# A DRAM copy issued later, and half a projection block moved ahead of a row chunk, in a hybrid decoder step

## What was changed

The copy of the repeated bias rows (DRAM to DRAM, 1728 KB) is issued later on GpSimd's queue: no longer after the gathers of the paged keys and the load of the window keys, but after the index keys have been sent out. And the first half of late block 1 (one tile) is streamed and multiplied before row chunk 1 instead of behind it, with the norm sum 1 in it; the query sum 1 and the norm sums 2 and 3 go into its second half.

```diff
--- before.py
+++ after.py
@@ -115,7 +115,7 @@
             order += ada(i, *range(4 * h, 4 * h + 4))
         if s == 12:
             order += [("iq", i, 0) for i in range(len(IQ_K))]
-    order += row(0) + late(0) + row(1) + late(1) + row(2)
+    order += row(0) + late(0) + late(1, 0) + row(1) + late(1, 1) + row(2)
     order += late(2, 0) + w1p(0, 1, 2, 3) + late(2, 1) + w1p(4, 5, 6, 7) + late(3, 0) + w1p(8, 9, 10, 11) + late(3, 1) + w1p(12, 13, 14, 15) + row(3)
     order += late(4, 0) + ada(8, 0, 1, 2, 3, 4) + late(4, 1) + ada(8, 5, 6, 7) + late(5, 0) + ada(9) + late(5, 1) + ada(10, 0, 1, 2, 3)
     order += late(6, 0) + ada(10, 4, 5, 6, 7) + late(6, 1) + ada(11)
@@ -516,7 +516,6 @@
                     pool.wait_ge(s_keys[i % 2], 16 * (i // 2))
                 gather(pkeys[:, i * KW:(i + 1) * KW], I["pool_keys"], i, s_keys[i % 2])
             pool.dma_start(kwinS[:, :], I["win_keys"]).then_inc(s_kwin, 16)
-            pool.dma_start(d_rep.rearrange("p (h x) -> p h x", h=12), bass.AP(d_rows.tensor, d_rows.offset + SC0, [[0, NQ], [XL, 12], [1, TXL]])).then_inc(b_rep, 16)
 
             def send_keys(blk):
                 pool.wait_ge(*complete(blk))
@@ -528,6 +527,7 @@
 
             pool.wait_ge(qi_ok, 1)
             pool.dma_start(O["ikT"], ikO[:, :]).then_inc(d_out, 16)
+            pool.dma_start(d_rep.rearrange("p (h x) -> p h x", h=12), bass.AP(d_rows.tensor, d_rows.offset + SC0, [[0, NQ], [XL, 12], [1, TXL]])).then_inc(b_rep, 16)
             for blk in (("kcmp", 0), ("kcmp", 1), ("vcmp", 0)):
                 send_keys(blk)
             pool.wait_ge(ws_ev, 5)
@@ -952,12 +952,10 @@
             prompt_dots(3)
             late_half(0, 0, {2: [(query_sum, 0)]})
             late_half(0, 1, {4: [(norm_sum, 0)]})
+            late_half(1, 0, {4: [(norm_sum, 1)]})
             for q in range(8):
                 row_tile(1, q)
-                if q == 3:
-                    norm_sum(1)
-            late_half(1, 0, {2: [(query_sum, 1)], 6: [(norm_sum, 2)]})
-            late_half(1, 1, {4: [(norm_sum, 3)]})
+            late_half(1, 1, {1: [(query_sum, 1)], 3: [(norm_sum, 2)], 6: [(norm_sum, 3)]})
             for q in range(8):
                 row_tile(2, q)
                 if q == 2:
```

## What the kernel has to compute

```python
mod = jax.nn.silu(c) @ w_ada + b_ada                      # "ada" tiles
h = rms_norm(x, norm_g) * (1.0 + scale) + shift
(a_q, a_kv, a_gate, a_silu, b_in, b_silu,
 c_q, c_kv, c_iq, c_ik, c_iw, c_silu) = split_columns(h @ w_in)   # "kq", "kv", "iq", "row" tiles
# A: compressed, selected and window attention, scores + T5 position bias
s_w = einsum('btkgd,bskd->btkgs', qg, kw) * scale + pair_bias(rel_w)
# B: trailing means.  C: attention over the top-k keys of a small indexer
dots = relu(einsum('bthd,bsd->bths', qi, kidx))
top_v, top_i = lax.top_k(score, n_keep)
# mixed = concat(o_a * silu, o_b * silu, o_c * silu)
y = x + gate * (mixed @ w_out)                            # "out" tiles
```

## Where the time went without the edit

| | before |
|---|---|
| median of 3 runs | 681.51 us |
| profiled execution, its own time | 687.82 us |
| its span (slowest core, 6) | 686.0 us |
| spans of the 8 cores | 662.3 to 686.0 us |
| TensorE busy | 631.4 us (92%) |
| weight loads busy | 496.9 us (72%) |
| VectorE busy | 335.4 us (49%) |
| ScalarE / GpSimd busy | 90.0 / 84.6 us |
| DMA traffic | 160.37 MB, mean 234 GB/s |
| share of the chain that ended last | TensorE 67%, VectorE 20%, DMA 9% |
| mean granted TensorE clock, core 6 | 0.948 |

### One profiled run, no edit

One profiled execution on the slowest core, in us unless ns is written; L12 is line 12 of the kernel. 1 busy time (PEld: TensorE's weight loads), 2 busy tenths in 40 slices (PEclk: granted clock), 3 DMA queues, 4 the chain that ended last, 5 costly groups with the idle time before them and its releaser, 6 DMA issues.

```text
span 686.0 us, 9362 instructions; the slowest of 8 cores (662.3 to 686.0 us)
## 1 busy us (share of the span) xinstructions
PE 631.4 (92%) x3984; PEld 496.9 (72%) x3984; DVE 335.4 (49%) x542; ACT 90.0 (13%) x206; POOL 84.6 (12%) x110
## 2 busy tenths in 40 slices
PE   2198999999955999999989999999999999999998
PEld 0185756776731767688979977976756789989998
DVE  1414423011220132148999899499999576522000
ACT  0014212120000001212110000201120132120000
POOL 5400001222100000000400500010012350000000
PEclk9998999999986999999995699999999689999999
DMA  8899987999999946172954657877998776547880
GB/s 251 281 271 333 307 267 224 304 323 317 319 115 221 330 152 232 56 217 71 252 186 126 187 210 253 300 236 230 342 295 304 242 232 194 185 119 247 289 304 26
DMA packets 45785, 160.37 MB, mean 234 GB/s; under 512 B 6611, under 2 KB 7555, under 8 KB 45123
## 3 DMA queue, kind: packets, MB, share of 16 engines
q1 hardware_dynamic: 38880, 139.79, 63.1%
q0 software_dynamic: 5856, 18.74, 11.3%
q10 hardware_dynamic: 1008, 1.25, 0.6%
HBM read 158.45 MB, written 4.14 MB: 237 GB/s over the span
## 4 chain that ended last, share of the span: by engine, by line
PE 67%; DVE 20%; DMA 9%; POOL 2%; issue 1%; ACT 0%; SPq 0%; DVEq 0%
PE bank L805 15%; PE bank L696 14%; PE bank L1206 8%; DMA ring<-in_stream 8%; PE bank L645 7%; DVE wrk L1744 6%; DVE st L1743 6%; PE bank L785 4%; PE bank L601 4%; PE bank L827 2%; POOL raw L496 2%; DVE wkp L1732 2%; DVE st L1731 2%; PE bank L712 1%; DVE rs L1696 1%
## 5 line engine op out<-in xcount | busy, mean ns | idle before, releaser
L805 PEld LDWEIGHTS bank<-hO,ring 128*128 128x128 f32 x1024 | 135.8, 216 | 10.0 <-issue 9.5
L805 PE MATMUL bank<-hO,ring 128*128 128x68 f32 (+1 forms) x1024 | 137.1, 299 | 2.2 <-DVE zqA L1757 2.2
L785 PE MATMUL bank<-hT,ring 128*128 128x258 f32 x448 | 104.6, 387 | 0.0
L696 PE MATMUL bank<-hT,ring 128*128 128x258 f32 x448 | 104.1, 385 | 0.5 <-DMA ring<-in_stream 0.5
L696 PEld LDWEIGHTS bank<-hT,ring 128*128 128x128 f32 x448 | 83.0, 189 | 23.3 <-issue 9.7
L785 PEld LDWEIGHTS bank<-hT,ring 128*128 128x128 f32 x448 | 84.6, 192 | 18.1 <-issue 5.8
L645 PE MATMUL bank<-xt,ring 128*128 128x256 f32 x256 | 63.5, 406 | 21.6 <-DVE xt L1588 18.3
L645 PEld LDWEIGHTS bank<-xt,ring 128*128 128x128 f32 x256 | 50.9, 203 | 39.7 <-DVE xt L1588 20.1
L601 PE MATMUL bank<-ring,cpad 128*32 128x512 f32 x384 | 58.6, 626 | 18.9 <-DMA ring<-in_stream 18.8
L1743 DVE MAX8 st<-wrk 16x8 f32<-16x2052 f32 x32 | 73.2, 2288 | 1.1
L1744 DVE MATCH_REPLACE8 wrk<-st,wrk 16x2052 f32<-16x2052 f32 x32 | 72.6, 2270 | 0.0
(11 more groups left out here) (352 smaller groups left out, 519.2 us busy)
## 6 DMA issues: line engine op xcount, KB each, us to landing
ring<-in_stream SPq DMA_DIRECT2D x250, 512.0 KB, 6.4
hT<-in_xT SPq DMA_DIRECT2D x4, 1032.0 KB, 20.4
ring<-in_stream SPq DMA_DIRECT2D x5, 426.0 KB, 8.6
bias_repeated<-bias_rows POOLq DMA_DIRECT2D x1, 1728.0 KB, 35.5
ring<-in_stream SPq DMA_DIRECT2D x4, 384.0 KB, 6.8
bias<-bias_repeated POOLq DMA_DIRECT2D x12, 128.0 KB, 8.6
out_win_old<-in_win_rows POOLq DMA_DIRECT2D x1, 1016.0 KB, 8.2
xres<-in_x_own POOLq DMA_DIRECT2D x1, 544.0 KB, 7.3
```

The source lines that it names most:

```text
L696: last = mm(bank[b0 + f][:, 0:HALF], w[:, c0 + x * P:c0 + (x + 1) * P], hT3[:, 4 * q + x, halves[f]], start=(x == 0), stop=(x == 3))
L785: last = mm(bank[b0 + f][:, 0:HALF], w[:, x * P:(x + 1) * P], hT3[:, k, halves[f]], start=(k == 0), stop=(k == KD - 1))
L805: last = mm(b[:, y * n:(y + 1) * n], w[:, x * 512 + y * P:x * 512 + (y + 1) * P], hO3[:, k, NB - n:NB], start=(k == 0 and y == 0), stop=(k ...
```

## On the chip

The kernel now needs 3.8% less time.

| | before | after |
|---|---|---|
| median | 684.98 us (4 runs, 681.1 to 699.74) | 658.9 us (4 runs, 652.53 to 659.6) |
| ratio | | 0.9621, 95% interval 0.9513 to 0.9728 |
| profiled execution, its own time | 687.82 us | 659.38 us |
| its span | 686.0 us (core 6) | 657.6 us (core 5) |
| spans of the 8 cores | 662.3 to 686.0 us | 643.8 to 657.6 us |

The kernel became faster by 3.8%. The median of before was 681.51 us when the prediction was made; one more run beside the new kernel made it 684.98 us. Some executions show a lower TensorE clock on a whole die; ratios leave them out, and on the chip of the first four experiments they were so many that its medians are wide, so those experiments are read from single stretches of the trace.

The account below looks back on a forecast made before the run. The prediction took the kernel to be bound by the weight stream where the bias copy runs. From 681.5 us it subtracted 20 and added 2, giving 663.5 us; it stated 662 us, range 650 to 671.

Parts of the forecast that it names:

- The main cause: From 189 us the bias-row copy cuts weight-stream traffic to about 110 GB/s and TensorE waits; about 20 us lost.
- The work between: Between modulation product (188.73 us) and key product (220.02 us), 31.3 us pass, of which 11.2 us are work.
- The price of the new place: Behind the index-key send the copy slows the stream as much, but ring tiles cover it: at most 2 us new waiting.
- its own sum: Whole kernel: 681.5 - 20 + 2 is 663.5 us, beside a stated forecast of 662 us.
- The swap: Half of late block 1 and row chunk 1 trade places: equal work moved, no gain entered.
- the 0.5 us that it "may cost": At the query sum, which now follows its row chunk more closely: a possible cost of 0.5 us.
- The whole gain: In all later stages, which follow TensorE, the whole gain should arrive.
- The half-speed stretch behind that 2.25 us wait: After the wait before the third row chunk, 48 matmuls take 9.71 us; this may shift for better or worse.
- The strongest rival: In its new place the copy starves the row chunks; TensorE loses 20 us, about 681 us; within 2% had 0.13.

Follow-up runs that it names:

- the first four experiments: Against the kernel before (713.43 us): copy moved alone 682.63 us; reordering alone 710.38 us. Against the changed kernel: half the heads copied early 691.83 us; extra other-rows copy 686.96 us.

## Review

### Why the prediction was right, and where it was not

**The main cause was right: the DRAM to DRAM copy of the bias rows starved the weight stream.** The prediction put a loss of about 20 us on it. Measured on all cores, the stretch from the second index-key product (L690, 154 us on core 6 before) to the index rows (L712, 254 us there) went from 99.4 to 78.4 us in the mean, 21.0 us of the gain of 22.6 us (681.51 to 658.9 us; 26.1 us by the four-run median of before). With the copy moved and nothing else, the stretch was 78.0 to 80.5 us on the eight cores of one chip, and the kernel took 664.0 us where the kernel before took 684.9 us. With the reordering and the copy left in its place the stretch was 98.1 us, and with half of the copy left there 90.0 us. With the bias copy moved and a copy of the same form and size, but from other rows, put in its old place, it was 92.7 us.

**How the copy does it.** Between 192 and 212 us of the kernel before, on core 6, the copy moved 1.29 MB in 280 packets and took 72.2% of the DMA engines' time; the stream moved 1.01 MB in 279 packets, 50 GB/s, where it moves 328 GB/s alone (new kernel, 182 to 202 us). The packets went one for one, and a packet of the copy takes 0.83 us, one of the stream 0.18 us when it is alone. The Trainium skill, page "DMA: Bandwidth & Descriptors", section "Queues, rings and completion order", says that a DMA engine takes turns between its queue rows by whole packets; 280 to 279 agrees with that. But with the copy from other rows the counts were 265 to 520 in 14 us, so equal turns do not hold in every run. The stream needs nearly all of the DMA in this stage (with the key gathers beside it, a share of 0.99 to 1.00 at over 320 GB/s from 150 to 180 us on all cores), and it had built up no lead: the traffic falls at 189 us, and TensorE waits from 190.7 us on.

**The work between was sized too large.** The prediction took the way from a modulation product at 188.73 us to a key product at 220.02 us, 31.3 us, and counted 11.2 us of work in it, from rows of the kernel before. The index-key product of 3.57 us among them ran at a granted clock of 0.50; in the new kernel it takes 1.96 us, and the whole way takes 9.3 us. The loss at this place was 22.0 us, not 20. On core 6 the stretch fell by 21.2 us, of which 15.2 us were waits for the ring; the 6 us left fit matmuls at the lower clock, as the 3.57 us shows for one group.

**The price of the new place was put at "at most 2 us" and entered in full; it was 0.** The prediction said that the copy will slow the stream as much there, but that the ring holds at least ten tiles and the first row chunk takes eight. Queues of the new kernel, core 5, 245 to 265 us:

```profile
q0 software_dynamic: 345, 1.42, 66.6%
q1 hardware_dynamic: 368, 1.38, 29.8%
```

The stream's 1.38 MB are not the sign of the slowing, since without the copy it moved 1.21 MB in the same piece of the program before (core 6, 272 to 292 us): TensorE uses tiles slowly there, and there was little to load. The sign is the time from issue to landing of two tiles (the last figure, in us), in the new kernel from 242 to 252 us and in the kernel before from 269 to 279 us:

```profile
ring<-in_stream SPq DMA_DIRECT2D x2, 512.0 KB, 17.9
```

```profile
ring<-in_stream SPq DMA_DIRECT2D x2, 512.0 KB, 3.3
```

In the copy's old place the tiles took 29.0 us (192 to 212 us). So the stream was slowed, though less, and TensorE still had no wait for the ring from the index rows to the third row chunk on any core. The tiles of the ring covered it: the last two key tiles with the dots take 20 us (243 to 263 us), and the copy, issued at 241.4 us, had landed at 264.6 us, only 1.5 us after row chunk 0 had begun (4 to 8 us after on the other cores). The chunk's eight tiles in 19 us, by which the prediction measured the danger, were mostly used after the copy. With the measured terms the sum is 681.5 - 21 + 0 = 660.5 us instead of 663.5 us, and 658.9 us was measured. The forecast of 662 us lay 1.5 us under its own sum with no term for it, so that it came nearer than the sum is not to the argument's credit.

**The swap was rightly given nothing, and the 0.5 us that it "may cost" did not come.** The query sum follows its row chunk more closely, and the prediction allowed for a wait of TensorE. Its row (L815, 0.62 us at 320.73 us of core 5) has no wait in front. The stretch from the index rows to the third row chunk was 103.99 us after and 103.98 us before. TensorE still waits 2.25 us for VectorE in front of the third row chunk, and VectorE's order didn't change.

**The whole gain arrived.** The argument that later stages follow TensorE held. The mean span of the eight cores fell from 675.9 to 650.9 us, by 25.0 us: 0.3 us ahead of the stretch of the stall, 21.0 us in it, nothing in the next one, and 3.6 us behind the start of the third row chunk. The half-speed stretch behind that 2.25 us wait also stayed; the new kernel, core 5 (length; busy us of TensorE, weight loads, VectorE, ScalarE, GpSimd; granted clock, DMA share, GB/s):

```profile
331.00:345.00 14.00, 13.55 (x71) 13.21 (x71) 13.80 (x10) 0.84 (x2) 0.97 (x2) 0.61 0.45 144
345.00:370.00 25.00, 25.00 (x149) 22.52 (x152) 24.47 (x17) 0.89 (x2) 10.05 (x14) 0.67 0.53 171
```

The granted clock is 0.61 and 0.67, between the levels of 1.2 and 2.4 GHz, as it changes within the stretch: it was at the lower one from 334 to 361 us. On core 0 it was there only from 332 to 346 us. From the third row chunk to the end core 5 took 326.1 us and core 0 311.4 us. Over all cores this last part took 309.8 to 327.8 us before, 309.9 to 326.1 us after and 309.8 to 327.8 us with the copy alone moved. So equal programs differ in it by more than the 3.6 us, and no run shows that the gain beyond the 21.0 us comes from the change.

**The strongest rival fell.** It had the copy starve the row chunks in its new place and give the 20 us back. No core of the new kernel, and none of the kernel with the copy alone moved and the old order of the chunks, waited for the ring there.

### What to carry to other kernels

A copy from DRAM to DRAM in pieces of 2304 bytes costs far more than its megabytes: here 1.7 MB beside a stream that needed the whole DMA cost 21 us of TensorE time, and nothing at a place 60 us later where the ring was full and TensorE used its tiles slowly. Look for the place by the DMA share and by the slices in which the rate drops to nought, and count packets and their share of the engines' time, not bytes. When a change has two parts, price each by its own stretch; the second part here moved equal work in front of a wait that another engine ends, and up to that wait it was worth nothing; behind it the runs are too far apart to tell.

### What the runs showed of the hardware that was not expected

Packets of a DRAM to DRAM copy took 0.83 us when all 64 repeats read the same 12 rows, and 0.38 us when they read 768 different places at multiples of 4096 bytes, with the same piece size and count. Whether the repeats or the alignment make the difference is open. The same copy later, with less stream beside it, took 0.666 x 16 x 20 us / 345 = 0.62 us a packet (the queue held two small transfers of results as well) and landed in 23.2 us instead of 35.5 us.

On one chip, with the copy alone moved, four of eight cores (4 to 7) ran at a mean granted clock of 0.81 to 0.82 from 40 to 200 us, though TensorE was busy for 49.7 of 50 and 110 of 110 us of it on three of them, and lost 20 us: the second index-key product began at 170 to 172 us there and at 150 to 152 us on the other four. With the reordering alone, on the same chip, it was cores 0, 1, 4 and 5. What sets it off was not tested.
